# Block 1, query and key stage: conv taps moved beside the ropes, queries' high parts moved behind the last token copy and between the compression's steps

**Profiler page.** The page is one execution under the profiler, slowest core; times in us unless marked ns, Lnnn a source line. Parts: engine busy times, 40 slices in busy tenths (PEclk is TensorE's granted clock), DMA queues, the critical chain, the costliest instruction groups (busy, mean ns, idle before and its releaser), DMA issues.

```text
span 2919.3 us, 38262 instructions
## 1 busy us (share of the span) xinstructions
PE 2747.3 (94%) x13198; PEld 2257.1 (77%) x13198; DVE 1615.2 (55%) x2594; ACT 1013.5 (35%) x1754; POOL 1047.9 (36%) x463
## 2 busy tenths in 40 slices
PE   7998999999999989989999999999899999999997
PEld 5876888777888867878887777787577777778775
DVE  6878787573423375466657735545623445654353
ACT  3225555533222253443324411112425543211133
POOL 3432000134444433344334344344332124444443
PEclk9999999999999999999999999999899999999999
DMA  3242000132322222221112222222231112222222
GB/s 128 90 141 80 15 16 16 37 115 95 101 91 96 93 83 86 80 89 59 57 43 80 96 94 87 93 94 87 68 100 59 44 58 88 93 94 94 94 93 87
DMA packets 66299, 234.36 MB, mean 80 GB/s; under 512 B 7515, under 2 KB 9860, under 8 KB 66188
## 3 DMA queue, kind: packets, MB, share of 16 engines
q1 hardware_dynamic: 58176, 211.84, 21.8%
q10 hardware_dynamic: 8012, 21.05, 2.1%
HBM read 228.61 MB, written 2.16 MB: 79 GB/s over the span
## 4 chain that ended last, share of the span: by engine, by line
issue 55%; PE 30%; POOL 12%; DVE 1%; ACT 1%; POOLq 1%; DVEq 0%; ACTq 0%
POOL w_lo L405 12%; PE bank L2295 8%; PE bank L2297 8%; PE bank L2296 8%; PE bank L2798 2%; PE bank L2787 2%; PE bank L2477 1%; DVE bank L1589 0%; PE bank L2454 0%; POOLq L409 0%; DVE big_r L1659 0%; PE bank L2836 0%; PE bank L2822 0%; PE bank L2837 0%; PE bank L2774 0%
## 5 line engine op out<-in xcount | busy, mean ns | idle before, releaser
L405 POOL TENSOR_TENSOR w_lo<-raw,w_hi 128x1024 fp32r<-128x1024 f32 x398 | 975.0, 2450 | 1816.3 <-ACT w_hi L496 1676.1
L2295 PE MATMUL bank<-act,w_hi 128*128 128x512 f32 x3128 | 1265.0, 404 | 89.1 <-POOL w_lo L405 22.1
L2297 PE MATMUL bank<-act,w_lo 128*128 128x512 f32 x3128 | 1232.3, 394 | 0.0
L2296 PE MATMUL bank<-act,w_hi 128*128 128x512 f32 x3128 | 1230.7, 393 | 0.0
L2295 PEld LDWEIGHTS bank<-act,w_hi 128*128 128x128 f32 x3128 | 595.2, 190 | 250.2 <-issue 94.0
L496 ACT CAST w_hi<-raw 128x1024 fp32r<-128x1024 f32 x397 | 416.8, 1050 | 948.3 <-PE bank L2297 937.6
L2297 PEld LDWEIGHTS bank<-act,w_lo 128*128 128x128 f32 x3128 | 594.6, 190 | 128.0
L2296 PEld LDWEIGHTS bank<-act,w_hi 128*128 128x128 f32 x3128 | 595.7, 190 | 120.8 <-issue 5.3
L1477 DVE TENSOR_TENSOR X<-X,bank 128x512 f32 x56 | 38.5, 688 | 251.8 <-PE bank L2297 251.7
L1825 DVE CAST act<-tmp 128x512 f32 x64 | 142.8, 2231 | 10.0 <-DVE tmp L1821 5.2
L1589 DVE SCALAR_TENSOR_TENSOR bank<-big,cols,bank 128x512 f32<-128x512 f32 x174 | 116.8, 750 | 0.3
(11 more groups left out here) (388 smaller groups left out, 2874.1 us busy)
## 6 DMA issues: line engine op xcount, KB each, us to landing
raw<-in_w_dram SPq DMA_DIRECT2D x402, 512.0 KB, 3.2
act_f<-head_rows ACTq DMA_DIRECT2D x8, 768.0 KB, 4.1
act_f<-in_cw1k_dram ACTq DMA_DIRECT2D x4, 512.0 KB, 3.9
out_dram<-X ACTq DMA_DIRECT2D x4, 512.0 KB, 2.7
cst<-in_consts_dram ACTq DMA_DIRECT2D x3, 648.5 KB, 4.0
X<-in_x_dram ACTq DMA_DIRECT2D x2, 512.0 KB, 6.6
X<-in_x_dram SPq DMA_DIRECT2D x2, 512.0 KB, 6.3
X<-big ACTq DMA_DIRECT2D x8, 128.0 KB, 3.8
```

The lines of the kernel that those rows point to most:

```text
L405: pool.tensor_tensor(w_lo[:, u], raw[:, u].rearrange("p (k n) -> p k n", k=KT), w_hi[:, u].bitcast(F32), ALU.subtract).then_inc(w_lo_ready, 1)
L2295: pe.matmul(o, l_hi, r_hi, start=start, stop=False)
L2296: pe.matmul(o, l_hi, r_lo, start=False, stop=False)
L2297: return pe.matmul(o, l_lo, r_hi, start=False, stop=stop)
```

**Old kernel.**

| | before |
|---|---|
| time, median of 3 runs | 2920.13 us (2919.54 to 2923.2) |
| profiled execution's own time | 2921.11 us |
| its span | 2919.3 us |
| PE (TensorE matmul) busy | 2747.3 us, 94% |
| DVE (VectorE) busy | 1615.2 us, 55% |
| ACT (ScalarE) busy | 1013.5 us, 35% |
| POOL (GpSimd) busy | 1047.9 us, 36% |

**Task.**

```python
h = rms_norm(x, norm_mix_g)
(q, kc, vc, ks_, vs_, kw, vw, g_nsa, u_a, u_b, g_attn, g_conv) = jnp.split(h @ w_in, split_idx, axis=-1)
q = apply_partial_rope(q.reshape(B, S, N_HEADS, HEAD_DIM), cos, sin)      # 16 heads of 64
k_c = compress_blocks(rk(kc), cmp_k_pos, cmp_k_w1, cmp_k_w2)              # rk: rope, too
v_c = compress_blocks(rv(vc), cmp_v_pos, cmp_v_w1, cmp_v_w2)
attn = nsa_attention(q, k_c, v_c, rk(ks_), rv(vs_), rk(kw), rv(vw), gates)
conv = conformer_conv(u_a, u_b, conv_w, ...)                              # depthwise, 31 taps
...
def compress_blocks(t, pos_emb, w1, w2):                                  # blocks of 32 positions, stride 16
    ...
    return jax.nn.silu((blocks + pos_emb) @ w1) @ w2
```

**Patch.** Two things. On VectorE, each turn of the qk stage takes one tap more (two in the four turns that also add the positions to the blocks): 80 taps in the 16 turns in place of 60, so that 28 are left for the eight pairs of queries in place of 48 (4 or 3 behind a pair in place of 6). On ScalarE, the high parts of pair 2 (heads 4 and 5) are made behind the last token-major copies and the three small weight passes, those of pair 1 between the hidden activation of the keys and the copy of its transpose, and those of pair 0 behind the copy of the compressed keys. Nothing else is changed: each tap and each part is computed as before.

```diff
                 token_major("token_major", 5, lambda k: [(V_TOK[:, k], slice(0, P))],
                             lambda k: ACT.Sigmoid if k == 4 else ACT.Copy,
-                            lambda k: [query_high(n) for n in ((), (), (7, 6), (5, 4), (3, 2))[k]], whole=True)
+                            lambda k: [query_high(n) for n in ((), (), (7, 6), (5, 4), (3,))[k]], whole=True)
                 tables(SILU)
...
                 for k in range(1, 4):
                     pass_hi(FC + k, (FC + k) % 2)
-                query_high(1)
-                query_high(0)
+                query_high(2)
                 a.wait_ge(cmp_sum, 1)
                 hidden_by_position(0)
+                query_high(1)
                 a.wait_ge(cmp_sum, 2)
                 hidden_turned(0)
                 a.wait_ge(pads_zero, 3)
                 a.wait_ge(cmp_sum, 3)
                 a.copy(KC_R[:, 0, :, 0:NCMP], bank[6][:, 0:124].rearrange("p (g n) -> p g n", g=NKV)).then_inc(kc_hi_made, 1)
+                query_high(0)
                 a.wait_ge(mm_done, FC + 4)
                 hidden_by_position(1)
...
                     if 10 <= j < 14:
                         blocks_with_positions((j - 10) // 2, j % 2)
-                    n = 7 - 3 * with_rope - 4 * (10 <= j < 14)
+                    n = 8 - 3 * with_rope - 3 * (10 <= j < 14)
                     conv_taps(taken, taken + n, in_psum)
                     taken += n
```

**Predicted.** TensorE was taken to bound the kernel, except where ScalarE's order stops it. The wait's 6 to 6.5 us and the clock's 2.6, against pair 0's 1.3 to 2, were put at about 8 us: 2912.0 us, range 2908.5 to 2915.5.

**Effect.** Change in run time: -0.38%.

| | before | with the change |
|---|---|---|
| time, median of 7 runs each | 2919.54 us (2918.2 to 2923.47) | 2909.84 us (2908.16 to 2914.23) |
| ratio, 95% interval | | 0.9962 (0.9951 to 0.9973) |
| span of the profiled execution | 2919.3 us | 2908.1 us |
| VectorE, from the first low part of the queries to the first score reduction | 230.63 to 293.52 us | 230.22 to 284.38 us |
| TensorE, first product of the attention | 290.94 us | 280.77 us |

By the ratio the kernel is 11.1 us faster (0.38%), 7.9 to 14.3 us by the interval; the medians in the table differ by 9.7 us. 8 had been forecast.

The account below looks back on a forecast made before the run.

Parts of the forecast that it names:

- The taps beside the ropes cost nothing: Rope stretch, VectorE: two taps (1.35 us) just fit the 1.46 us idle per unit ahead of a rope; nothing is paid.
- strongest way to the other side: Ropes beside two taps run late, four units lose 1 us each on TensorE, pairs hold hidden activations: 2923 us; slower overall 0.03.
- TensorE's wait, 6 to 6.5 us: Ahead of the compression: moving pair 2 behind the last token copy frees it from VectorE, saving TensorE 6 to 6.5 us.
- the 13.5 us of VectorE's work that move away: Query stretch: 20 of 48 taps move into the rope stretch, at 0.675 us each, shedding 13.5 us of VectorE work.
- pairs 1 and 0 waiting for low parts and eating the 6.6 us: Compression, adverse case: both pairs, still waiting for low parts, hold the hidden activations and eat the 6.6 us; with late ropes, 2923 us.
- ScalarE's 8.60 us of idle time behind the last token-major unit: ScalarE idles 8.60 us there for query low parts, then makes pair 2's high part before copying the bank TensorE wants.
- The clock, 2.6 us: Compression's first 16 records: if TensorE keeps its clock, they drop from 6.14 to about 3.5 us, another 2.6.
- Pair 0 in front of the second hidden activation, 1.3 to 2 us: Compression: pair 0, now behind the compressed keys' copy, makes TensorE wait some 1.3 to 2 us more at the second hidden activation.
- The first gate unit: Attention gate: its first unit, once at 276.39, starts near 268.3 and what follows shifts with it, about 8 us.

**Why the forecast gain was right in its direction and too small.**

**Main cause.** The kernel became 11.1 us faster (ratio 0.9962, 0.9951 to 0.9973), since two things were done together that are worth less apart: VectorE's chain between the ropes and the attention was shortened by 20 convolution taps, and ScalarE stopped waiting for that chain ahead of the last token copy. With the new order of ScalarE alone the kernel was 2.6 us faster (0 to 5.3), with the taps alone 4.7 us (2.0 to 7.3), with the taps and nothing but pair 2 of the queries moved 10.8 us.

**Why it takes both.** Before, VectorE ran from the first low part of the queries at 230.63 us to the first reduction of scores at 293.52 us with 0.7 us of idle time. The compressed scores of the attention's second head cannot begin before that reduction and the subtraction behind it, which ended at 294.13 us; TensorE, by its own path, began them at 294.18. The two paths arrived together, so shortening one alone leaves the other. With ScalarE's new order alone, TensorE's wait at the token copy fell from 6.63 to 0.25 us, as it does with the whole change, but waits of 4.80 and 1.51 us stood in the compression (0.69 and none before) and one of 3.21 us at the scores, all behind VectorE's chain, which still ended at 292.19 us. With the taps alone VectorE had 7.4 us to wait for ScalarE's high parts of the keys. With both, the chain ended at 284.38 us. The traces, one execution each, show that the whole is more than its halves:

| starts, us from the start of the span | before | ScalarE's order alone | taps alone | both |
|---|---|---|---|---|
| last swap beside the ropes | 221.2 | 220.9 | 220.6 | 220.8 |
| TensorE's first product of the attention | 290.94 | 286.78 | 286.93 | 280.77 |
| VectorE's first reduction of scores | 293.52 | 292.19 | 289.29 | 284.38 |
| last product of the attention's window scores | 533.4 | 533.8 | 529.2 | 523.3 |

At the last of these products ScalarE's order alone has gained nothing, the taps alone 4.2 us, both 10.1 us.

**The taps beside the ropes cost nothing: right.** The forecast set 1.35 us for two taps against 1.46 us of idle time and said they just fit. VectorE ran through those four turns without idle time, TensorE stayed busy from 135 to 235 us without a gap, and the last swap ran at 220.8 us, 0.4 us earlier than before, the same lead as at the first swap (126.4 against 126.8 us). The loss of 1 us in each of four units, which the forecast had as its strongest way to the other side, did not come.

**TensorE's wait, 6 to 6.5 us: right in size, wrong in what it stands on.** It fell by 6.38 us. But the forecast took it for the cost itself: its sum has no term for the 13.5 us of VectorE's work that move away. The run with ScalarE's order alone shows that the wait can go and nearly all of the time stay: the wait was the place where the delay showed, and VectorE's chain, once the wait was gone, held the end of the stretch. The forecast named a part of this, pairs 1 and 0 waiting for low parts and eating the 6.6 us, but only together with ropes that run late. It also has ScalarE's 8.60 us of idle time behind the last token-major unit; they began at 241.66 us, some 3.5 us before that unit's end, so that the copy (at 251.52 us) came some 6.4 us later than it could have, and not 8.6.

**The clock, 2.6 us: right for the records named, too small for the stretch.** The 16 records behind the wait fell from 6.14 to 3.72 us (2.42). The forecast left out the transposes ahead of them (1.11 to 0.66) and the two gate units that follow, which took 12.55 us from the first start to the last end before (276.39 to 288.94) and 11.65 after (267.13 to 278.78). Seven of their 48 matmuls took 0.54 us or more before and two after, where the others take some 0.4. With the transposes that is 1.35 us. The granted clock between 235 and 260 us rose from 0.80 to 1.00. TensorE has two levels, 1.2 and 2.4 GHz; what it did before the fall was to stand still for 6.63 us, and a wait of 3.99 us, in the run with the taps alone, left the records nearly as slow (5.74 us). The Trainium skill, "Advanced Engine Details and Errata", section "Clock Domains", says that the array's clock is gated to 1.2 GHz when it is idle; the slow records behind these two waits agree.

**Pair 0 in front of the second hidden activation, 1.3 to 2 us: right.** TensorE's wait there grew by 1.39 us. What was missed is that it cost less than that: the split of the gate's weights behind it had once waited 0.99 us for its data, and now found it landed. The first gate unit began at 267.13 us where 268.3 had been set.

**The step that failed: the size of the sum.** In the stretch the forecast had about 8 us (its terms, 6 to 6.5 and 2.6 less 1.3 to 2, give 6.6 to 7.8); the first product of the attention came 10.17 us earlier, 9.8 after taking off the 0.4 us by which this execution was ahead at the first swap already. Two terms were mis-sized. The clock, set at 2.6 us, gave back 3.8 (2.42 in the row named, 1.35 in the rows left out). Pair 0's wait, set at 1.3 to 2 us, cost 0.4 net (1.39 less the 1.0 us that the gate's weights were waited for). With what was measured, 6.38 and 3.8 less 0.4, the sum is 9.8. Some 1 us more in the profiled execution arose behind the attention (a lead of 10.1 us at its last scores, 11.2 at the end), in code that is the same. It is not put down to the change: with ScalarE's order alone, the profiled execution lost 2.6 us in the same code (0.4 us late at the last scores, 3.0 at the end). The range began at 2908.5 us, too close under a sum that had counted a lifted clock in one row alone: the ratio makes 2908.4 us of the 2919.54 us before, while the median of 2909.84 lies just above that bound.

**What to carry to other kernels.**

Where one engine waits for a second that waits for a third, look at the third's timeline over the whole stretch before pricing the visible wait: if that engine has no gap up to the next stage's first need, removing the wait moves it and doesn't remove it. Then change the order and shorten the chain together, and judge each half beside the other, as here one half alone gained nothing that lasted to the end of the attention. And when a wait disappears that had brought the clock down, count the clock's return in all rows behind the wait, not in the slowest one alone.

**What the runs showed of the hardware.**

Moving a chain in time changes which of its instructions meet another engine's. The four casts of masks on VectorE took 0.63 us before and 2.84 us after (they start at 267.85 us), and here GpSimd's low part ran in the same time. Timelines of both engines after:

```profile
268.20 2.41 POOL L405 TENSOR_TENSOR w_lo<-raw,w_hi 128x1024 fp32r<-128x1024 f32 x1 [1.22 <-ACT w_hi L496]
...
267.85 2.84 DVE L1671 CAST big_r<-cst 128x128 fp32r<-128x128 f32 x4
270.62 0.27 DVE L1673 TENSOR_TENSOR big_r<-bank,big_r 128x124 fp32r<-128x124 f32 x1
```

and before, where GpSimd's low part met the four small products ahead of the casts instead:

```profile
276.76 2.38 POOL L405 TENSOR_TENSOR w_lo<-raw,w_hi 128x1024 fp32r<-128x1024 f32 x1 [0.52 <-ACT w_hi L496]
...
276.14 3.03 DVE L1666 TENSOR_SCALAR big<-big,cst 128x16 f32<-128x16 f32 x4
279.21 0.63 DVE L1670 CAST big_r<-cst 128x128 fp32r<-128x128 f32 x4
```

Each time the group ends when GpSimd does: the casts after at 270.7 us and GpSimd at 270.6, the products before at 279.2 and GpSimd at 279.1. The products took 1.31 us after and 1.04 us, with no GpSimd instruction beside them, in the run with ScalarE's order alone. The second pair of low parts of the queries, with both inputs in SBUF, shows the same: 3.26 us from 235.50 us after the change beside a GpSimd instruction of 235.10 to 237.50 us, 1.39 us where GpSimd is still. The Trainium skill, "GPSIMD Engine Reference", section 1 "Specifications", says that GpSimd's SBUF interfaces are shared with VectorE's and contended by VectorE instructions with two SBUF inputs or in a 2-port perf mode; the trace agrees for the low parts, which have two SBUF inputs. Which mode the casts and the products ran in, no run here shows.

VectorE shed some 10.7 us of its chain (62.2 us busy before, 51.5 after, from the lengths of the chain less its idle time) where the 20 taps alone would have given 13.5. The second pair of low parts is 1.3 us longer (1.94 before), casts and products together 0.5 us, and the key low parts 0.7 us (12.80 before, 13.53 after).
